# Convolution and retention branches emitted in turn by two generators, with one diagonal buffer and a split PSUM ring

## The chip, the cores and the metric

The kernel runs on all 8 cores of one Trainium2 chip. Each core takes two of the 16 sequences (4,096 tokens) and works alone; there is no traffic between cores. The metric is the device time in microseconds of the slowest core.

## The reference

One encoder block. After a layer norm, one wide projection feeds two branches: a gated causal depthwise convolution of width 31, and a chunked retention of 4 heads. They are merged by gates and normalised, and a feed-forward part follows.

```python
h = layer_norm(x, ln0_g, ln0_b)
z = h @ w_in[i]
cv, cg, q, k, v, g, ga, gb = jnp.split(z, SPLIT_IDX, axis=-1)
u = cv * jax.nn.sigmoid(cg)
u = causal_depthwise_conv(u, conv_dw_w[i], conv_dw_b[i])
u = jax.nn.silu(layer_norm(u, conv_ln_g[i], conv_ln_b[i]))
y_conv = u @ w_conv_o[i] + b_conv_o[i]
q = rotary(q.reshape(bsz, seq, RET_HEADS, RET_DK), positions)
k = rotary(k.reshape(bsz, seq, RET_HEADS, RET_DK), positions) * (RET_DK ** -0.5)
r = head_group_norm(chunk_retention(q, k, v, log_gamma), ret_gn_g[i])
y_ret = (jax.nn.silu(g) * r) @ w_ret_o[i]
mix = jax.nn.sigmoid(ga + b_gate[i, 0]) * y_conv + jax.nn.sigmoid(gb + b_gate[i, 1]) * y_ret
h = layer_norm(DEEPNORM_ALPHA * h + mix @ w_out[i], ln1_g[i], ln1_b[i])
```

Behind it come the FFN (up, causal width-3 convolution, silu gate, down), a gated per-layer embedding, and the last layer norm.

## The kernel before

**Tiling.** The tokens of a core are cut into 8 blocks of 512 (`for blk in range(nblk)`, L476). Within a block features lie on the 128 partitions and the 512 tokens on the free axis, so that most matmuls are 128x128 by 128x512. Weights are cast to bf16 once, in a prologue that stores them to HBM, and are then streamed through a ring of four SBUF slots (`wload`, L446, tile WR).

**Order.** Every operation is appended to its engine's own list (`Sched.op`, L88). An engine runs its list strictly in that order; between engines only the data dependencies found at append time (`_waits`, L54) make semaphore waits. So the order in which the Python code emits work is the order of each queue.

**A block** goes through these stages:

- Input norm and transposes (L483 to L510), and the rotary angles, worked out on DVE and ACT into CS (L520 to L541).
- Stage B, the convolution branch (L551 to L602). Eight projections of cg with a sigmoid into FC (L561) and eight of cv multiplied by it into U (L570), in two halves; two features share a weight load. Then, for each of 8 feature tiles f, DVE builds 31 diagonal matrices in DG (L574, two buffers `g = f % 2`), TensorE runs 31 matmuls against shifted views of U (L580), and ACT reads the result three times, into FA, BA and RTT (L581 to L583). `ln_stats` (L586) sums over features with ones-matmuls, a square root on ACT and a reciprocal on DVE (L465); `ln_norm` and a Silu fill BA (L587 to L589). Four pairs of a gate projection and the output projection follow (L590 to L602).
- Stage C, the retention branch (L607 to L691), head by head: q and k projections with six DVE operations each for the rotation (L608 to L621); V and G projections (L622 to L634); eight transposes of K and four scaled copies into KZ (L635 to L640). Then four chunks `tti`: scores `psc`, masked by DVE into SD (L669), the output `py` (L672 to L674), two state products `pk` which DVE adds to SF (L678) and ACT copies to SBF (L679); `g1` takes the statistics of `py` on DVE with a square root on ACT, `g2` makes ACT read `py` into RN, `g3` multiplies RN by the gate. Finally four groups `e4` of transposes through the bank PSB, each copied to RTT by ACT (L688 to L691).
- The merge (L692), w_out and norm 1, the FFN up part (L739), PLE and down (L781), norm 2, and the output.

PSUM has seven banks `PSF` in one ring (`next_ps`, L321) for everything, and PSB for bf16 transposes. U and the tiles of a head (QT, KT, KZ, VV, SD, RB) are views of the same SBUF tile HID, so the profile calls them all HID; RTT, FC and FA serve both branches one after the other.

Of the kernel before, what the change touches and what calls it, by code (L numbers as in the profile page):

```python
# [15 lines left out]
TB = 512  # L16
# [244 lines left out]
def build_nc(nblk=NBLK, stop=None):  # L261
# [17 lines left out]
    with contextlib.ExitStack() as st:  # L279
# [29 lines left out]
        DG = sb("DG", [128, 2, 31, 128], BF16)  # L309
# [68 lines left out]
        bUH, bDG = Buf("uh"), [Buf("dg0"), Buf("dg1")]  # L378
# [7 lines left out]
        U = HID[:, 0:8 * 542].rearrange("p (f t) -> p f t", f=8)  # L386
# [55 lines left out]
        alias_barrier(bstg_b, bU + hid_groups["head"] + bHID)  # L442
# [33 lines left out]
        for blk in range(nblk):  # L476
# [74 lines left out]
            for f in range(8):  # L551
                cp(U[:, f, 0:30], UH[:, f, :], [bUH], [bU[f]])
            for half in range(2):
                for cpair in range(2):
                    W, bW = wload("w_in", 4 + half * 2 + cpair)
                    for q in range(2):
                        fi = cpair * 2 + q
                        pb, bpb = next_ps()
                        for kt in range(8):
                            mm(pb[:], W[:, kt, q * 128:(q + 1) * 128], HB[:, kt, :], kt == 0, kt == 7, [bW, bHB[kt]], [bpb])  # L560
                        act(FC[:, fi, :], pb[:], AF.Sigmoid, [bpb], [bFC[fi]])  # L561
                for cpair in range(2):
                    W, bW = wload("w_in", half * 2 + cpair)
                    for q in range(2):
                        fi = cpair * 2 + q
                        f = half * 4 + fi
                        pb, bpb = next_ps()
                        for kt in range(8):
                            mm(pb[:], W[:, kt, q * 128:(q + 1) * 128], HB[:, kt, :], kt == 0, kt == 7, [bW, bHB[kt]], [bpb])
                        tt(U[:, f, 30:542], pb[:], FC[:, fi, :], ALU.mult, [bpb, bFC[fi]], [bU[f]])  # L570
            o_cdw, _ = PCOLS["cdw"]
            for f in range(8):
                g = f % 2
                S.op("dve", (lambda g_, f_: lambda e: e.tensor_tensor(  # L574
                    out=DG[:, g_, :, :], in0=IDB[:].unsqueeze(1).broadcast_to([128, 31, 128]),
                    in1=PAR[:, o_cdw + f_ * 31:o_cdw + (f_ + 1) * 31].unsqueeze(2).broadcast_to([128, 31, 128]), op=ALU.mult))(g, f),
                    [bID, bPAR], [bDG[g]])
                pb, bpb = next_ps()
                for kk in range(31):
                    mm(pb[:], DG[:, g, kk, :], U[:, f, kk:kk + 512], kk == 0, kk == 30, [bDG[g], bU[f]], [bpb])  # L580
                act(FA[:, f, :], pb[:], AF.Identity, [bpb, bPAR], [bFA[f]], bias=pc("cdb", f))  # L581
                act(BA[:, f, :], pb[:], AF.Square, [bpb, bPAR], [bBA[f]], bias=pc("cdb", f))
                act(RTT[:, f, :], pb[:], AF.Identity, [bpb, bPAR], [bRTT[f]], bias=pc("cdb", f))  # L583
            for f in range(8):
                cp(UH[:, f, :], U[:, f, 512:542], [bU[f]], [bUH])
            ln_stats(RTT, bRTT, BA, bBA)  # L586
            for f in range(8):  # L587
                ln_norm(FA, bFA, f)
                act(BA[:, f, :], FA[:, f, :], AF.Silu, [bFA[f], bPAR], [bBA[f]], bias=pc("clb", f), scale=pc("clg", f))  # L589
            for mp in range(4):  # L590
                Wg, bWg = wload("w_in", 32 + mp)
                Wc, bWc = wload("w_conv_o", mp)
                for q in range(2):
                    m = mp * 2 + q
                    pg, bpg = next_ps()
                    for kt in range(8):
                        mm(pg[:], Wg[:, kt, q * 128:(q + 1) * 128], HB[:, kt, :], kt == 0, kt == 7, [bWg, bHB[kt]], [bpg])
                    act(FC[:, q, :], pg[:], AF.Sigmoid, [bpg, bPAR], [bFC[q]], bias=pc("bg0", m))
                    pb, bpb = next_ps()
                    for kt in range(8):  # L600
                        mm(pb[:], Wc[:, kt, q * 128:(q + 1) * 128], BA[:, kt, :], kt == 0, kt == 7, [bWc, bBA[kt]], [bpb])
                    stt(FA[:, m, :], pb[:], pc("bco", m), FC[:, q, :], ALU.add, ALU.mult, [bpb, bPAR, bFC[q]], [bFA[m]])  # L602

            if stop == 'B':
                break
            alias_barrier(bU, hid_groups["head"])
            for h in range(H):  # L607
                for which, (dst, bdst, cbase) in enumerate(((QT, bQT, 8 + h), (KT_, bKT, 12 + h))):  # L608
                    W, bW = wload("w_in", cbase)
                    pa, bpa = next_ps()  # L610
                    pbb, bpbb = next_ps()
                    for kt in range(8):
                        mm(pa[:], W[:, kt, 0:128], HB[:, kt, :], kt == 0, kt == 7, [bW, bHB[kt]], [bpa])
                    for kt in range(8):
                        mm(pbb[:], W[:, kt, 128:256], HB[:, kt, :], kt == 0, kt == 7, [bW, bHB[kt]], [bpbb])
                    tt(RT[:, 0, :], pa[:], COS, ALU.mult, [bpa, bCS], [bRT[0]])
                    tt(RT[:, 1, :], pbb[:], SIN, ALU.mult, [bpbb, bCS], [bRT[1]])
                    tt(dst[:, 0, :], RT[:, 0, :], RT[:, 1, :], ALU.subtract, [bRT[0], bRT[1]], [bdst])
                    tt(RT[:, 0, :], pbb[:], COS, ALU.mult, [bpbb, bCS], [bRT[0]])
                    tt(RT[:, 1, :], pa[:], SIN, ALU.mult, [bpa, bCS], [bRT[1]])  # L620
                    tt(dst[:, 1, :], RT[:, 0, :], RT[:, 1, :], ALU.add, [bRT[0], bRT[1]], [bdst])  # L621
                for part in range(2):  # L622
                    Ws = [wload("w_in", (16 if part == 0 else 24) + 2 * h + c2) for c2 in range(2)]
                    for tti in range(4):
                        pb, bpb = next_ps()
                        for c2 in range(2):
                            W, bW = Ws[c2]
                            for kt in range(8):
                                mm(pb[:, c2 * 256:(c2 + 1) * 256], HB[:, kt, tti * 128:(tti + 1) * 128], W[:, kt, :], kt == 0, kt == 7,
                                   [bW, bHB[kt]], [bpb])  # L630
                        if part == 0:
                            act(VV[:, tti, :], pb[:], AF.Copy, [bpb], [bVV])
                        else:
                            act(FC[:, tti, :], pb[:], AF.Silu, [bpb], [bFC[tti]])  # L634
                for tti in range(4):  # L635
                    for d in range(2):
                        tr(PSB[:, (tti * 2 + d) * 128:(tti * 2 + d + 1) * 128], KT_[:, d, tti * 128:(tti + 1) * 128], IDB[:],
                           [bKT, bID], [bPSB])
                for tti in range(4):
                    act(KZ[:, tti, :], PSB[:, tti * 256:(tti + 1) * 256], AF.Copy, [bPSB, bPAR], [bKZ], scale=pc("zs", h))  # L640
                pys = {}

                def g1(tti):
                    c0 = 64 + tti * 16
                    bsm = bSMR[tti]
                    py, bpy = pys[tti]
                    S.op("dve", (lambda p_, c_: lambda e: e.bn_stats(out=SMALL[:, c_:c_ + 6], in_=p_[:]))(py, c0), [bpy], [bsm])  # L647
                    S.op("dve", (lambda c_: lambda e: e.bn_aggr(out=SMALL[:, c_ + 6:c_ + 8], in_=SMALL[:, c_:c_ + 6]))(c0), [bsm], [bsm])
                    act(SMALL[:, c0 + 8:c0 + 9], SMALL[:, c0 + 7:c0 + 8], AF.Sqrt, [bsm, bPAR], [bsm], bias=pc("epsx", h))

                def g2(tti):
                    c0 = 64 + tti * 16
                    bsm = bSMR[tti]
                    py, bpy = pys[tti]
                    rn = tti % 2
# [4 lines left out]
                def g3(tti):  # L660
                    rn = tti % 2
                    tt(RB_[:, tti, :], RN[:, rn, :], FC[:, tti, :], ALU.mult, [bRN[rn], bFC[tti]], [bRB])

                for tti in range(4):
                    tsl = slice(tti * 128, (tti + 1) * 128)
                    psc, bpsc = next_ps()
                    for d in range(2):
# [199 lines left out]
```

How the kernel before makes its waits and increments, by code:

```python
                def body(eng):  # L139
                    for i, o in enumerate(self.ops[engname]):
                        for (key, val, kind) in o["waits"]:
                            if kind == "c":
                                eng.wait_ge(sems[key][val % NS], cum[key][val])
                            else:
                                eng.wait_ge(sems[key], val)
                        if o["fn"] is None:
                            continue
                        ins = o["fn"](eng)
                        if o["inc"] is not None:
                            ins.then_inc(sems[o["inc"][0]], o["inc"][1])
                        elif o["need"]:
                            ins.then_inc(sems[engname][i % NS], 1)
```

## Time and profile before

| | us |
|---|---|
| two timed runs | 6118.73 and 6444.15, median 6281.44 |
| the profiled execution, its time | 6072.88 |
| its span, first to last instruction, slowest core | 6071.2 |
| spans of the 8 cores | 6055.4 to 6071.2 |
| TensorE (PE) busy | 3904.6, 64% |
| VectorE (DVE) busy | 2753.4, 45% |
| ScalarE (ACT) busy | 2093.3, 34% |
| mean granted TensorE clock | 0.836 to 0.838 of full speed |

The profile's engines are PE (matmul), PEld (weight load, which runs beside PE), DVE, ACT and SP, whose queue issues the DMAs. A row of the timeline gives a start, a length, the engine, the line and the tiles; in brackets stands how long that engine was idle just before and what ended the idle time. Most instructions carry the line of a helper (L333 for matmuls, L344 for activations), so the tile names tell them apart. The eight blocks repeat each other; the block whose stage B runs from 1912 us on is the one that is read below. At the full clock (2.4 GHz) 128x512 matmuls follow each other every 0.216 us, at the half clock (1.2 GHz) every 0.427 us.

### The profile page before, as it was taken

The numbers are of one execution on the slowest core, as the hardware profiler recorded it, in microseconds if no ns is written. First come the engines' busy times: TensorE is split into PE (matmuls) and PEld (weight loads), VectorE is DVE, ScalarE is ACT, GpSimd is POOL, SyncE is SP. The second block draws the span as 40 slices with busy tenths as digits, with TensorE's granted clock in tenths as the row PEclk, the third lists the DMA queues.
The fourth block names the chain that finished last, engine by engine and source line by source line (L and its number), as shares of the span: only waits on it lengthen the run. The fifth ranks groups of instructions, "written<-read, shape, count | busy, mean of one in ns | idle before, by whom it ended". The sixth has DMA issues, their size and how long they took to land.

```text
span 6071.2 us, 61462 instructions; the slowest of 8 cores (6055.4 to 6071.2 us)
## 1 busy us (share of the span) xinstructions
PE 3904.6 (64%) x18688; PEld 1881.5 (31%) x18688; DVE 2753.4 (45%) x4886; ACT 2093.3 (34%) x3448; POOL 0.2 (0%) x4
## 2 busy tenths in 40 slices
PE   0006677586775768677775867767675867757686
PEld 0002332233332433234322343223332343323332
DVE  1215437353464436453374435553373433644354
ACT  1112334324333333333343333333343333433333
POOL 0000000000000000000000000000000000000000
PEclk9999779797897869877787878978797877978798
DMA  9992223221232113212223112222132222321132
GB/s 311 326 320 86 70 73 100 80 71 58 85 109 76 62 50 115 80 55 86 81 89 94 59 62 91 87 71 70 63 108 73 68 70 77 103 83 52 59 106 85
DMA packets 162226, 586.57 MB, mean 97 GB/s; under 512 B 17648, under 2 KB 26480, under 8 KB 151408
## 3 DMA queue, kind: packets, MB, share of 16 engines
q1 hardware_dynamic: 161904, 582.64, 29.5%
q8 instruction: 158, 2.59, 0.2%
q14 instruction: 164, 1.34, 0.1%
HBM read 516.51 MB, written 66.06 MB: 96 GB/s over the span
## 4 chain that ended last, share of the span: by engine, by line
PE 47%; DVE 26%; DMA 10%; ACT 9%; issue 8%; DVEq 1%; SPq 0%; ACTq 0%
PE PS L333 45%; DVE FA L356 10%; DVE HID L347 3%; DVE HT L347 2%; DVE SF L356 2%; DMA WR<-w_ffn_down_bf 2%; ACT HT L344 2%; ACT HID L344 1%; DMA HT<-w_in 1%; DVE FA L347 1%; DVE SMALL L647 1%; DMA FA<-w_in 1%; ACT RN L344 1%; PE PSB L336 1%; ACT RTT L344 1%
## 5 line engine op out<-in xcount | busy, mean ns | idle before, releaser
L333 PE MATMUL PS<-BA,WR 128*128 128x512 bf16 x4352 | 1065.9, 391 | 376.7 <-DVE BA L359 137.4
L333 PE MATMUL PS<-BB,WR 128*128 128x512 bf16 x3072 | 787.2, 416 | 70.6 <-DMA WR<-w_in_bf 60.3
L333 PEld LDWEIGHTS PS<-BA,WR 128*128 128x128 bf16 x4352 | 415.9, 99 | 1004.7 <-issue 574.9
L356 DVE SCALAR_TENSOR_TENSOR FA<-PS,PAR,FA 128x511 f32<-128x511 f32 x704 | 525.5, 746 | 59.8 <-ACT FA L344 21.7
L336 PE MATMUL PS<-IDF,XS 128*128 128x128 f32 x256 | 62.1, 424 | 720.5 <-ACT XS L344 720.5
L344 ACT ACTIVATE FA<-PS,PAR 128x512 f32<-128x512 f32 x416 | 316.6, 761 | 510.8 <-PE PS L333 441.6
L333 PEld LDWEIGHTS PS<-BB,WR 128*128 128x128 bf16 x3072 | 322.7, 106 | 495.8 <-issue 196.8
L333 PE MATMUL PS<-HID,DG 128*128 128x512 bf16 x1984 | 447.6, 389 | 43.1 <-DVE DG L574 43.1
L333 PE MATMUL PS<-HID 128*128 128x512 bf16 (+1 forms) x640 | 224.9, 435 | 372.2 <-ACT RN L344 211.9
L333 PE MATMUL PS<-WR,BB 128*128 128x256 bf16 x4096 | 452.4, 273 | 0.0
L333 PEld LDWEIGHTS PS<-WR,BB 128*128 128x128 bf16 x4096 | 400.8, 98 | 53.2
L333 PE MATMUL PS<-HID,WR 128*128 128x512 bf16 x1408 | 341.4, 402 | 97.1 <-DMA WR<-w_ffn_down_bf 97.1
L574 DVE TENSOR_TENSOR DG<-IDB,PAR 128x3968 bf16<-128x3968 bf16 x64 | 273.9, 4290 | 137.9 <-PE PS L333 137.9
L356 DVE SCALAR_TENSOR_TENSOR SF<-SF,PS 128x512 f32<-128x512 f32 x256 | 164.6, 684 | 290.1 <-PE PS L333 290.0
L333 PEld LDWEIGHTS PS<-HID,DG 128*128 128x128 bf16 x1984 | 195.9, 99 | 294.8 <-issue 70.1
L347 DVE TENSOR_TENSOR RT<-PS,CS 128x512 f32<-128x512 f32 x256 | 168.0, 688 | 262.6 <-PE PS L333 252.3
L347 DVE TENSOR_TENSOR FC<-PS,FC 128x512 f32<-128x512 f32 x128 | 88.6, 692 | 435.2 <-PE PS L333 308.2
L344 ACT ACTIVATE SBF<-SF 128x512 bf16<-128x512 f32 x256 | 157.0, 629 | 357.7 <-DVE SF L356 356.5
L336 PEld LDWEIGHTS PS<-IDF,XS 128*128 128x128 f32 x256 | 50.2, 223 | 730.9 <-issue 730.9
L344 ACT ACTIVATE FC<-PS,PAR 128x512 f32<-128x512 f32 x192 | 130.9, 682 | 398.2 <-PE PS L333 397.9
L344 ACT ACTIVATE BB<-HT 128x512 bf16<-128x512 f32 x128 | 80.7, 630 | 541.7 <-DVE HT L347 464.3
L344 ACT ACT_TABLE_LOAD x145 | 186.0, 1283 | 228.3 <-DVE RT L356 81.5
(91 smaller groups left out, 4069.8 us busy)
## 6 DMA issues: line engine op xcount, KB each, us to landing
WR<-w_in_bf SPq DMA_DIRECT2D x320, 512.0 KB, 3.7
WR<-w_ffn_up_bf SPq DMA_DIRECT2D x176, 512.0 KB, 3.6
WR<-w_ffn_down_bf SPq DMA_DIRECT2D x128, 352.0 KB, 3.1
WR<-w_ret_o_bf SPq DMA_DIRECT2D x64, 512.0 KB, 4.0
FA<-w_in SPq DMA_DIRECT2D x20, 1024.0 KB, 12.1
HT<-w_in SPq DMA_DIRECT2D x20, 1024.0 KB, 12.3
w_in_bf<-HID SPq DMA_DIRECT2D x40, 512.0 KB, 9.1
XS<-x SPq DMA_DIRECT2D x32, 512.0 KB, 3.5
```

The source lines that it names most:

```text
L333: S.op("pe", lambda e: e.matmul(out, lhsT=lhsT, rhs=rhs, start=start, stop=stop), r, w)
L336: S.op("pe", lambda e: e.transpose(out, in_, ident), r, w)
L344: S.op("act", lambda e: e.activation(out=out, in_=in_, func=func, **kw), r, w)
L347: S.op("dve", lambda e: e.tensor_tensor(out=out, in0=in0, in1=in1, op=op), r, w)
L356: S.op("dve", lambda e: e.scalar_tensor_tensor(out=out, in0=in0, scalar=scalar, in1=in1, op0=op0, op1=op1), r, w)
L574: S.op("dve", (lambda g_, f_: lambda e: e.tensor_tensor(out=DG[:, g_, :, :], in0=IDB[:].unsqueeze(1).broadcast_to([128, 31, 128]), in1=PAR ...
L647: S.op("dve", (lambda p_, c_: lambda e: e.bn_stats(out=SMALL[:, c_:c_ + 6], in_=p_[:]))(py, c0), [bpy], [bsm])
```

## The change

Stages B and C become two generators, and the block's loop takes one step of each in turn until both are done. `stageB` has 29 steps: 8 pairs of projections, 8 convolutions, the statistics, 8 normalisations, 4 gate pairs. `stageC` has 16 steps per head, 64 in all: q, k, V, G, 4 copies to KZ, 4 chunks, 4 transposed groups. In a chunk the step ends after `g1`; `g2` and `g3` come with the next step. To let both branches be alive at once, U gets a tile of its own (UU), stage B gets its own gate tile FCB, and its bf16 copies go to RTT 8 to 15. DG loses its second buffer. The PSUM ring shrinks from seven banks to five everywhere, and `py` alternates between the two others.

```diff
-        DG = sb("DG", [128, 2, 31, 128], BF16)
+        DG = sb("DG", [128, 31, 128], BF16)
+        UU = sb("UU", [128, 8, 542], BF16)
+        FCB = sb("FCB", [128, 4, TB], F32)
...
-            i = ps_rr[0] % 7
+            i = ps_rr[0] % 5
             ps_rr[0] += 1
             return PSF[i], bPS[i]
+
+        def py_ps(t):
+            return PSF[5 + t % 2], bPS[5 + t % 2]
...
-        U = HID[:, 0:8 * 542].rearrange("p (f t) -> p f t", f=8)
+        U = UU
...
+            def stageB():
...
+                for f in range(8):
+                    g = 0
+                    S.op("dve", (lambda g_, f_: lambda e: e.tensor_tensor(
+                        out=DG[:, :, :], in0=IDB[:].unsqueeze(1).broadcast_to([128, 31, 128]),
+                        in1=PAR[:, o_cdw + f_ * 31:o_cdw + (f_ + 1) * 31].unsqueeze(2).broadcast_to([128, 31, 128]), op=ALU.mult))(g, f),
+                        [bID, bPAR], [bDG])
+                    pb, bpb = next_ps()
+                    for kk in range(31):
+                        mm(pb[:], DG[:, kk, :], U[:, f, kk:kk + 512], kk == 0, kk == 30, [bDG, bU[f]], [bpb])
+                    act(FA[:, f, :], pb[:], AF.Identity, [bpb, bPAR], [bFA[f]], bias=pc("cdb", f))
+                    act(BA[:, f, :], pb[:], AF.Square, [bpb, bPAR], [bBA[f]], bias=pc("cdb", f))
+                    act(RTT[:, 8 + f, :], pb[:], AF.Identity, [bpb, bPAR], [bRTT[8 + f]], bias=pc("cdb", f))
+                    yield
...
+                ln_stats(RTT[:, 8:16, :], bRTT[8:16], BA, bBA)
+                yield
+                for f in range(8):
+                    ln_norm(FA, bFA, f)
+                    act(BA[:, f, :], FA[:, f, :], AF.Silu, [bFA[f], bPAR], [bBA[f]], bias=pc("clb", f), scale=pc("clg", f))
+                    yield
...
+            def stageC():
...
+                        tt(SD[:, tti, :], psc[:, 0:128], MK[:, h, :], ALU.mult, [bpsc, bMK], [bSD])
+                        py, bpy = py_ps(tti)
...
+                        g1(tti)
+                        yield
+                        if tti >= 1:
+                            g2(tti - 1)
+                        if tti >= 2:
+                            g3(tti - 2)
+                    g2(3)
+                    g3(2)
+                    g3(3)
...
+            gens = [stageB(), stageC()]
+            while gens:
+                for g_ in list(gens):
+                    try:
+                        next(g_)
+                    except StopIteration:
+                        gens.remove(g_)
```

## Rows read from the trace of the kernel before

**Rows 1.** Windows, by stage: us, busy of each engine, PEclk, DMA share, GB/s
```profile
1943.00:2004.00 61.00, 55.68 (x250) 24.67 (x251) 36.20 (x17) 14.45 (x22) 0.00 (x0) 0.94 0.03 10
2004.00:2027.00 23.00, 9.32 (x31) 2.75 (x29) 14.35 (x18) 12.94 (x16) 0.00 (x0) 0.70 0.00 0
2106.00:2160.00 54.00, 34.72 (x214) 20.90 (x213) 21.03 (x44) 20.80 (x35) 0.00 (x0) 0.72 0.19 59
2351.00:2463.00 112.00, 85.92 (x362) 34.31 (x361) 94.82 (x199) 52.40 (x113) 0.00 (x0) 0.94 0.31 102
```

**Rows 2.** Waits of PE, whole span: total us, times, longest us
```profile
PE PS L333 <- ACT RN L344: 211.9, 64, 3.6
PE PSB L336 <- DVE HID L347: 167.4, 32, 5.5
PE PS L333 <- ACT BA L344: 101.7, 56, 8.4
PE PS L333 <- DVE DG L574: 43.1, 8, 5.4
```

**Rows 3.** Timeline of the eight convolutions of one block
```profile
1943.78 8.48 DVE L574 TENSOR_TENSOR DG<-IDB,PAR 128x3968 bf16<-128x3968 bf16 x2
1948.32 55.57 PE L333 MATMUL PS<-HID,DG 128*128 128x512 bf16 x248 [5.39 <-DVE DG L574]
1957.05 0.69 ACT L344 ACTIVATE FA<-PS,PAR 128x512 f32<-128x512 f32 x1 [20.22 <-PE PS L333]
1957.06 4.29 DVE L574 TENSOR_TENSOR DG<-IDB,PAR 128x3968 bf16<-128x3968 bf16 x1 [4.79 <-PE PS L333]
1958.61 0.69 ACT L344 ACTIVATE RTT<-PS,PAR 128x512 bf16<-128x512 f32 x1
1963.76 4.29 DVE L574 TENSOR_TENSOR DG<-IDB,PAR 128x3968 bf16<-128x3968 bf16 x1 [2.42 <-PE PS L333]
```

**Rows 4.** Timeline of head 0: projections, chunks, transposes, start of head 1
```profile
2053.14 7.07 PE L333 MATMUL PS<-BB,WR 128*128 128x512 bf16 x32
2074.47 0.28 PE L333 MATMUL PS<-HID 128*128 128x128 bf16 x2
2075.40 0.38 PE L333 MATMUL PS<-HID 128*128 128x512 bf16 x1 [0.66 <-DVE HID L347]
2085.70 0.37 PE L333 MATMUL PS<-HID 128*128 128x128 bf16 x2 [3.29 <-ACT RN L344]
2086.62 0.59 PE L333 MATMUL PS<-HID 128*128 128x512 bf16 x1 [0.55 <-DVE HID L347]
2088.66 1.29 DVE L356 SCALAR_TENSOR_TENSOR SF<-SF,PS 128x512 f32<-128x512 f32 x2 [2.19 <-PE PS L333]
2090.66 0.18 DVE L648 BATCH_NORM_AGGREGATE SMALL<-SMALL 128x2 f32<-128x6 f32 x1
2091.28 0.78 ACT L344 ACTIVATE RN<-PS,SMALL 128x512 f32<-128x512 f32 x1
2100.95 0.58 PE L336 MATMUL PSB<-IDB,HID 128*128 128x128 bf16 x4 [5.54 <-DVE HID L347]
2102.37 0.59 PE L336 MATMUL PSB<-IDB,HID 128*128 128x128 bf16 x4 [0.84 <-ACT RTT L344]
2105.59 8.73 PE L333 MATMUL PS<-BB,WR 128*128 128x512 bf16 x32
2159.40 5.89 PE L333 MATMUL PS<-BB,WR 128*128 128x512 bf16 x17
```

**Rows 5.** Timeline of the convolution's layer norm and the first gate
```profile
2003.72 1.67 PE L333 MATMUL PS<-RTT,ONB 128*128 128x512 bf16 x7
2011.54 3.35 DVE L465 RECIPROCAL ST<-ST 128x512 f32<-128x512 f32 x1 [2.19 <-ACT ST L344]
2014.81 11.22 DVE L347 TENSOR_TENSOR FA<-FA,ST 128x512 f32<-128x512 f32 x16
2018.62 1.29 PE L333 MATMUL PS<-BA,WR 128*128 128x512 bf16 x2 [8.41 <-ACT BA L344]
2027.02 1.28 ACT L344 ACT_TABLE_LOAD   x1
2028.31 0.69 ACT L344 ACTIVATE FC<-PS,PAR 128x512 f32<-128x512 f32 x1
```

**Rows 6.** Timeline of stage B's start: first projections and first sigmoids
```profile
1912.58 30.35 PE L333 MATMUL PS<-BB,WR 128*128 128x512 bf16 x128 [9.36 <-DMA WR<-w_in_bf]
1926.16 2.07 ACT L344 ACTIVATE FC<-PS 128x512 f32<-128x512 f32 x4
```

More of the change, by code:

```diff
@@ L377, in build_nc @@
         bBB = [Buf("bb%d" % f) for f in range(8)]
-        bUH, bDG = Buf("uh"), [Buf("dg0"), Buf("dg1")]
+        bUH, bDG = Buf("uh"), Buf("dg")
+        bFCB = [Buf("fcb%d" % f) for f in range(4)]
         bRTT = [Buf("rtt%d" % i) for i in range(16)]
@@ L441, in build_nc @@
         alias_barrier(bstg_f, bHT)
-        alias_barrier(bstg_b, bU + hid_groups["head"] + bHID)
+        alias_barrier(bstg_b, hid_groups["head"] + bHID)
         wr_rr = [0]
@@ L550, in build_nc @@
                         S.op("dve", (lambda h_, d_: lambda e: e.memset(SBF[:, h_, d_, :], 0.0))(h, d), [], [bSB[h][d]])
[L551 to L555, printed above, removed]
-                    for q in range(2):
-                        fi = cpair * 2 + q
+            def stageB():
+                for f in range(8):
+                    cp(U[:, f, 0:30], UH[:, f, :], [bUH], [bU[f]])
+                for half in range(2):
+                    for cpair in range(2):
+                        W, bW = wload("w_in", 4 + half * 2 + cpair)
+                        for q in range(2):
+                            fi = cpair * 2 + q
+                            pb, bpb = next_ps()
+                            for kt in range(8):
+                                mm(pb[:], W[:, kt, q * 128:(q + 1) * 128], HB[:, kt, :], kt == 0, kt == 7, [bW, bHB[kt]], [bpb])
+                            act(FCB[:, fi, :], pb[:], AF.Sigmoid, [bpb], [bFCB[fi]])
+                        yield
+                    for cpair in range(2):
+                        W, bW = wload("w_in", half * 2 + cpair)
+                        for q in range(2):
+                            fi = cpair * 2 + q
+                            f = half * 4 + fi
+                            pb, bpb = next_ps()
+                            for kt in range(8):
+                                mm(pb[:], W[:, kt, q * 128:(q + 1) * 128], HB[:, kt, :], kt == 0, kt == 7, [bW, bHB[kt]], [bpb])
+                            tt(U[:, f, 30:542], pb[:], FCB[:, fi, :], ALU.mult, [bpb, bFCB[fi]], [bU[f]])
+                        yield
+                o_cdw, _ = PCOLS["cdw"]
+                for f in range(8):
[4 more added lines that the diff above has]
+                        [bID, bPAR], [bDG])
+                    pb, bpb = next_ps()
+                    for kk in range(31):
[4 more added lines that the diff above has]
+                    yield
+                for f in range(8):
+                    cp(UH[:, f, :], U[:, f, 512:542], [bU[f]], [bUH])
+                ln_stats(RTT[:, 8:16, :], bRTT[8:16], BA, bBA)
+                yield
+                for f in range(8):
+                    ln_norm(FA, bFA, f)
+                    act(BA[:, f, :], FA[:, f, :], AF.Silu, [bFA[f], bPAR], [bBA[f]], bias=pc("clb", f), scale=pc("clg", f))
+                    yield
+                for mp in range(4):
+                    Wg, bWg = wload("w_in", 32 + mp)
+                    Wc, bWc = wload("w_conv_o", mp)
+                    for q in range(2):
+                        m = mp * 2 + q
+                        pg, bpg = next_ps()
+                        for kt in range(8):
+                            mm(pg[:], Wg[:, kt, q * 128:(q + 1) * 128], HB[:, kt, :], kt == 0, kt == 7, [bWg, bHB[kt]], [bpg])
+                        act(FCB[:, q, :], pg[:], AF.Sigmoid, [bpg, bPAR], [bFCB[q]], bias=pc("bg0", m))
@@ L571, in build_nc @@
[L571 to L623, printed above, removed]
-                    for tti in range(4):
[L625 to L655, printed above, removed]
-                    S.op("dve", (lambda c_: lambda e: e.reciprocal(out=SMALL[:, c_ + 8:c_ + 9], in_=SMALL[:, c_ + 8:c_ + 9]))(c0), [bsm], [bsm])
-                    stt(SMALL[:, c0 + 9:c0 + 10], SMALL[:, c0 + 6:c0 + 7], -1.0, SMALL[:, c0 + 8:c0 + 9], ALU.mult, ALU.mult, [bsm], [bsm])
-                    act(RN[:, rn, :], py[:], AF.Identity, [bpy, bsm], [bRN[rn]], bias=SMALL[:, c0 + 9:c0 + 10], scale=SMALL[:, c0 + 8:c0 + 9])
[L660 to L667, printed above, removed]
-                        mm(psc[:, 0:128], KT_[:, d, tsl], QT[:, d, tsl], d == 0, d == 1, [bKT, bQT], [bpsc])
-                    tt(SD[:, tti, :], psc[:, 0:128], MK[:, h, :], ALU.mult, [bpsc, bMK], [bSD])
-                    py, bpy = next_ps()
-                    pys[tti] = (py, bpy)
-                    mm(py[:], SD[:, tti, :], VV[:, tti, :], True, False, [bSD, bVV], [bpy])
-                    for d in range(2):
-                        mm(py[:], QT[:, d, tsl], SBF[:, h, d, :], False, d == 1, [bQT, bSB[h][d]], [bpy])
-                    for d in range(2):
-                        pk, bpk = next_ps()
-                        mm(pk[:], KZ[:, tti, d * 128:(d + 1) * 128], VV[:, tti, :], True, True, [bKZ, bVV], [bpk])
-                        stt(SF[:, h, d, :], SF[:, h, d, :], GC[h], pk[:], ALU.mult, ALU.add, [bSF[h][d], bpk], [bSF[h][d]])
-                        act(SBF[:, h, d, :], SF[:, h, d, :], AF.Copy, [bSF[h][d]], [bSB[h][d]])
-                    g1(tti)
-                    if tti >= 1:
-                        g2(tti - 1)
-                    if tti >= 2:
-                        g3(tti - 2)
-                g2(3)
-                g3(2)
-                g3(3)
-                for e4 in range(4):
-                    for tti in range(4):
-                        tr(PSB[:, tti * 128:(tti + 1) * 128], RB_[:, tti, e4 * 128:(e4 + 1) * 128], IDB[:], [bRB, bID], [bPSB])
-                    act(RTT[:, h * 4 + e4, :], PSB[:, 0:512], AF.Copy, [bPSB], [bRTT[h * 4 + e4]])
```

91 lines of the change are left out of this document (80 added, 11 removed).

## Prediction

> **What bounds the kernel now.** I read the page's busy times first, then the waits of PE, then the windows and the timeline of one block. PE is the engine with the longest work. It is idle mostly in a few places of each block. The windows show them [rows 1]: the convolutions keep PE busy for 55.7 of 61 us at a clock of 0.94; the layer norm behind them for 9.3 of 23 us at 0.70; a head of the retention for 34.7 of 54 us at 0.72. FFN up is the only stage with DVE as the bound (94.8 of 112 us). The waits name what the change could hide [rows 2]: the retention's chunks wait for RN (211.9 us in all), its transposes for the gated product (167.4), the gate projections for the normalised BA (101.7). For the diagonals PE waits only once in a block (5.39 us, 8 times, 43.1 in all), because DG has two buffers: while one convolution runs, DVE builds the next matrix.
>
> **Where the numbers of a step come from.** A diagonal build takes 4.29 us of DVE, and PE starts 4.54 us after a build starts (1943.78 to 1948.32) [rows 3]. The 248 matmuls of 8 convolutions last 55.4 us; later builds are 6.70 us apart, so a convolution at full clock is 6.70 and the first one, which follows the 5.39 us of idle time, is 8.55: about 9 matmuls at the half clock, 1.9 us more [rows 3]. A chunk at the full clock [rows 4]: `py` starts 0.93 after the scores; the two `pk` follow, and the SF update starts 1.1 after `py` (three matmuls of 0.216, and 0.5 for the first `pk` to arrive); the half-clock chunk shows 2.04 for that. From the SF start to the end of the aggregation are 2.1 us.
>
> **The convolution steps, B9 to B16, beside head 0's chunks and transposes.** With one DG buffer a build can't start before the last matmul of the convolution before, and in DVE's queue it stands behind the chunk emitted in between. So PE's queue reads conv, scores, py, pk, next conv, and DVE's reads SD, SF, statistics, next build. Nothing of one branch covers the other there; the waits add up. After a convolution's end:
>
> - chunks 0 and 1: 0.93 + 1.13 + 2.10 to the end of the chunk on DVE, 4.54 for build and start: 8.70 us to the next convolution.
> - chunks 2 and 3: `py` has two banks, so it also waits for RN of two chunks ago. That read is emitted in this step, and in ACT's queue behind the three reads of the convolution. They start 0.15 after its end and 0.78 apart [rows 3], RN (0.78) follows, so `py` starts at 3.4 instead of 0.93: 11.2 us.
> - B13: RN of chunks 2 and 3 stand behind the convolution's reads, and the build behind both gated products: it starts at about 4.95, plus 4.54: 9.5 us.
> - the last two gaps: only transposes (0.58) lie between: 0.18 + 4.54 = 4.72 us each.
>
> These are 2x8.70 + 2x11.2 + 9.5 + 2x4.72 = 58.7 us of gaps. After each PE has been idle 4 us or more at a stretch, so I let every convolution begin at the half clock, as the first does: 8x8.55 = 68.4. With the first build: 4.5 + 68.4 + 58.7 = 131.7 us. Before, the same work took 59.9 (1943.78 to 2003.72) [rows 3, 5] and, for head 0 from its scores to its last transpose, 31.0 (2074.47 to 2105.4) [rows 4]: 90.9. **Change: +40.8 us per block.** With every convolution but the first at the full clock it would be 13.1 less, +27.7.
>
> **The norm and gate steps, B17 to B29, beside head 1.** Before: 49.4 us (2003.72 to 2053.14) plus head 1's 53.8 (2105.59 to 2159.40) [rows 4, 5], 103.2. After, from the last convolution's end: 4.4 to the end of the statistics matmuls; q and k projections run while DVE waits for the square root. Then DVE has in its queue the reciprocal to 5.35, the q rotation (six operations, 4.2), one normalisation (11.22/8 = 1.4) [rows 5], the k rotation, seven more normalisations: done 25.1 after the statistics. PE has q, k, V and G, 21 us [rows 4], and stalls some 2.5 us for banks that the rotations still hold, 23.9 with K's transposes. KZ's copies stand in ACT's queue among the Silus, and `pk` of chunk 0 waits for them until about 29.6. Gate pair 0 brings PE to 38.7 (half clock at its start); three steps of 6.9 for a gate pair, 1.75 to `py` and 1.1 for its matmuls (9.7) and one last pair to 67.8; the tail to the first transposes 4.0 (before 5.54 of idle time), and 4.8 for four groups. 4.4 + 76.6 = 81.0. **Change: -22.2 us.** Here the interleaving does what it says: DVE's norm chain and the chunk's statistics lie under projections.
>
> **The first steps, B1 to B8, beside head 0's projections.** PE's work is the same (30.35 + 21). But the first sigmoid can't run before the rotary sines: it starts at 1926.16, 13.6 after the first matmul [rows 6]. Seven banks last 7x1.73 + 1.9 = 14.0 us, five last 10.5; the first bank comes free at 14.2 (the first sigmoid's 0.6 behind its start). PE stalls 3.7 us, and 1.9 more by the half clock after it: **+5.6** (at least 3.2, where before already stalls a little, at most 6).
>
> **Heads 2 and 3** run alone as before. Their scores no longer wait for a bank that RN must free (3.29 us) [rows 4]; `py` still does, so chunks 2 and 3 gain about 0.9 and 0.8 us each: **-3.5 for two heads**.
>
> **At nothing.** UU and FCB only remove dependencies. Five banks in FFN up: DVE needs 2.5 us per bank (112 us for 44), so four filled ones still cover PE's 1.9 us; without that cover each missed fill costs under 1 us. In the merge, w_out and down stages a bank is read within 1.5 us. The order of weight loads in SP's queue is that of PE's use, in both kernels, and no load falls into B9 to B16. Table loads on ACT: sigmoid, Silu and sqrt alternate more, by my count 23 instead of 18 per block, 6.4 us of ACT, which has slack in every step.
>
> The price of a switch is that of a row: a load of 1.28 us, with the next activation 1.29 after its start [rows 5]. The Trainium skill (ScalarE: Activation LUTs, sections What ACT_TABLE_LOAD costs and Table sets) puts a switch at about 2.66 us with a drain, and asks to batch calls by table set, which this change undoes; the row shows no drain behind the load. By the row the sum has nothing for it, by the page it would have the price of the last rival below.
>
> **The sum.** 40.8 - 22.2 + 5.6 - 3.5 = +20.7 us per block, 166 us for 8. Against the profiled execution (6072.9) that gives 6239. The lowest timed run shown is 46 us above it (6118.7), the median of the two is 6281.4 and the other run 6444.2; a timed run should therefore lie nearer 6285, and I give the middle, **6260**.
>
> **Rivals.**
>
> - *The clock holds (not slower).* If the gaps don't drop PE to the half clock, 13.1 + 1.9 + 1.9 us per block go: +3.8, 30 us in all, 6103 on the profiled basis. For it: PE is not wholly idle in the gaps. Against: in the chunks before, with idle stretches of 2 to 3 us only, matmuls are at half speed, and one idle stretch of 5.39 was enough. It decides (under 2%, 15.2 us per block) once three of the seven later convolutions start warm. Chance 0.17.
> - *The chunks really lie under the convolutions (faster).* If builds and chunk waits were hidden, B9 to B16 would be PE's work alone, about 70 us, and the sum -41 per block, 5745. It needs a build ahead of its convolution, which one buffer excludes. With half of it, -20 per block, 5910. Chance 0.08.
> - *The norm steps hide nothing.* ACT's queue mixes Silu, V, G and KZ copies; if these hold up the banks at each step, the 22.2 are not gained: +43 per block, 6416. For it: my own schedule already has KZ late by 3 us. Against: PE has 21 us of work that needs only early banks. Chance 0.12.
> - *Late sigmoids.* A gate step holds two table switches, one for the chunk's square root and one for the pair's sigmoids. If each cost twice the row's 1.28 us, ACT would reach the second sigmoid's end some 9.3 us after the pair's start (2.4 to the aggregation, 2x2.56, the root and two sigmoids 1.8), past the pair's 6.9, and hold up the next mask by 2.4 us: 3 times in 8 blocks, 58 us, 6297. Against: the row's 1.29. The page named above stands for it. Chance 0.05.
>
> **How the numbers follow.** The forecast case has 0.58. Its own range comes from 10 to 33 us per block: 6153 to 6379. The whole range leaves out the faster case and part of the clock case, and takes in the norm case and the distance between timed runs: 6130 to 6450. Within 2% (121 us, about what a measurement of this kernel can tell) is the clock case and the low end of the forecast: 0.22. Faster 0.08, slower 0.70.
>
> **What would show it.** PE should wait for DG about 64 times instead of 8, 4 to 7 us each, 300 us or more in all. The waits for BA should nearly vanish, those for RN should fall. Convolutions should be 15 to 20 us apart for chunks and about 13 in the last steps, with a clock near 0.75 there instead of 0.94. Table loads: about 185 instead of 145. A clock of 0.9 in the convolutions, or waits for DG under 150 us, would make the prediction wrong.

## The result

| | before | after |
|---|---|---|
| timed runs, median | 6167.7 us (10 runs, 6070.7 to 6444.2) | 6469.4 us (12 runs, 6255.2 to 6693.3) |
| profiled execution, span | 6071.2 us | 6253.3 us |
| PE waits for DG | 43.1 us, 8 times | 345.1 us, 64 times |
| table loads on ACT | 145 | 185 |

The change makes the kernel slower: the ratio of the times is 1.031, with a 95% interval of 1.024 to 1.038. In many executions of either kernel the cores of one die, or of both, are granted a lower clock and take several per cent longer; the ratio leaves those out, the medians hold them, and that is why the two medians lie further apart than the ratio says. The difference of the profiled spans, 182 us, is the one that is explained here: 22.8 us for each of the 8 blocks.

The waits of PE in the kernel after, whole span (total us, times, longest us), answer to [rows 2]:

```profile
PE PS L338 <- DVE DG L583: 345.1, 64, 6.5
PE PS L338 <- ACT RN L349: 181.8, 63, 3.4
PE PSB L341 <- DVE HID L352: 155.2, 32, 5.4
PE PS L338 <- ACT FCB L349: 37.9, 8, 8.9
```

The wait for DG has multiplied by eight. The wait for the normalised BA (101.7 us before) is gone from the list, and the one for RN has fallen from 211.9 to 181.8. The wait for the sigmoids, 9.3 us in 5 times before (there in FC), is now 37.9 us, once in every block.

The same block, cut by the stages of the change (windows of the kernel after: busy time and count of each engine, PEclk, DMA share, GB/s), answers to [rows 1]:

```profile
2024.00:2157.20 133.20, 78.24 (x283) 31.28 (x290) 48.18 (x49) 26.05 (x41) 0.00 (x0) 0.76 0.01 4
2157.20:2238.40 81.20, 62.10 (x356) 34.22 (x360) 40.73 (x70) 43.90 (x63) 0.00 (x0) 0.96 0.28 91
2238.40:2341.90 103.50, 67.30 (x422) 41.94 (x425) 41.75 (x88) 41.13 (x68) 0.00 (x0) 0.73 0.18 62
```

The first window is the convolutions beside head 0's chunks: PE is busy for 78 of 133 us, at a clock of 0.76 where the convolutions alone had 0.94. The second is the norm and gate steps beside head 1: PE is busy for 62 of 81 us at 0.96, where norm and head alone had 0.70 to 0.72. The third is heads 2 and 3.

Against the same work before:

| steps | before, us | after, us | difference | forecast |
|---|---|---|---|---|
| B1 to B8, head 0's projections | 52.5 | 59.0 | +6.5 | +5.6 |
| B9 to B16, head 0's chunks and transposes | 90.9 | 133.2 | +42.3 | +40.8 |
| B17 to B29, head 1 | 103.2 | 81.2 | -22.0 | -22.2 |
| heads 2 and 3 | 108.8 | 103.5 | -5.3 | -3.5 |
| sum | | | +21.5 | +20.7 |

The stages behind them (merge to output) moved by less than 1 us each: from the first matmul of FFN up to the first one of PLE, for example, 123.8 before and 124.1 after. What is left of the 22.8, 1.3 us per block, does not lie in those stages, which over all eight blocks differ by under 4 us in sum; it lies in blocks that lose more than this one. In blocks 0 and 4, the first of a sequence, DVE clears UH, SF and SBF with 17 memsets (530.07 to 538.97 in block 0, some 9 us). The kernel before has them too, but there q's rotation comes over 100 us later; now the rotation stands right behind them, and PE waits 6.87 and 4.92 us for it. From the first matmul to the first build are 64.1 and 64.7 us in these two blocks against 58.4 to 59.0 in blocks 1 to 3, 5 and 6. Set against the same blocks before, that is 5.4 us more in each, 1.3 per block over eight. Why block 0 loses another 6 us in the later steps, and block 7 some 6 less than the others, stays open.

The timeline of the kernel after shows how a pair of steps goes (start us, length us, engine, line; in brackets the idle time before and what ended it). Convolution 0, chunk 0, convolution 1:

```profile
2024.01 4.28 DVE L583 TENSOR_TENSOR DG<-IDB,PAR 128x3968 bf16<-128x3968 bf16 x1
2037.60 0.27 PE L338 MATMUL PS<-HID 128*128 128x128 bf16 x2
2038.41 0.38 PE L338 MATMUL PS<-HID 128*128 128x512 bf16 x1 [0.55 <-DVE HID L352]
2039.54 1.28 DVE L361 SCALAR_TENSOR_TENSOR SF<-SF,PS 128x512 f32<-128x512 f32 x2 [1.28 <-PE PS L338]
2041.64 4.26 DVE L583 TENSOR_TENSOR DG<-IDB,PAR 128x3968 bf16<-128x3968 bf16 x1
2046.04 9.00 PE L338 MATMUL PS<-UU,DG 128*128 128x512 bf16 x31 [6.39 <-DVE DG L583]
...
2072.10 0.27 PE L338 MATMUL PS<-HID 128*128 128x128 bf16 x2
2074.50 0.77 ACT L349 ACTIVATE RN<-PS,SMALL 128x512 f32<-128x512 f32 x1
2075.42 0.38 PE L338 MATMUL PS<-HID 128*128 128x512 bf16 x1 [3.05 <-ACT RN L349]
2078.71 4.26 DVE L583 TENSOR_TENSOR DG<-IDB,PAR 128x3968 bf16<-128x3968 bf16 x1
...
2117.59 4.28 DVE L583 TENSOR_TENSOR DG<-IDB,PAR 128x3968 bf16<-128x3968 bf16 x1
2117.81 0.58 PE L341 MATMUL PSB<-IDB,HID 128*128 128x128 bf16 x4 [4.75 <-DVE HID L352]
2130.69 4.29 DVE L583 TENSOR_TENSOR DG<-IDB,PAR 128x3968 bf16<-128x3968 bf16 x1 [8.82 <-PE PS L338]
2135.13 2.15 PE L338 MATMUL PS<-UU,DG 128*128 128x512 bf16 x6 [4.32 <-DVE DG L583]
```

The convolution ends, the scores start at 2037.60, the mask lets `py` start 0.81 later, SF follows, and only at 2041.64, right behind the statistics, does DVE build the next diagonals, while PE stands idle for 6.39 us. For chunks 2 and 3 `py` waits another 2.5 us for RN, which ACT writes from 2074.50 on, behind three reads of the convolution. The build of B14 (2117.59) stands behind both gated products, and the last two builds wait for nothing but the convolution's end (8.82 us of DVE idle).

### The profile page after: what moved, and what is told of

It is laid out like the page before. It is cut to its first block, busy times and chain, and to the rows that moved or that the text cites. A ratio compares the mean times of both kernels' runs of the same rounds, so it can differ in the third digit from the quotient of the medians.

```text
span 6253.3 us, 60727 instructions; the slowest of 8 cores (6234.0 to 6253.3 us)
## 1 busy us (share of the span) xinstructions
PE 3920.7 (63%) x18384; PEld 1899.0 (30%) x18688; DVE 2741.6 (44%) x4886; ACT 2126.2 (34%) x3488; POOL 0.2 (0%) x4
## 4 chain that ended last, share of the span: by engine, by line
PE 46%; DVE 27%; DMA 9%; ACT 8%; issue 8%; DVEq 1%; SPq 0%; ACTq 0%
PE PS L338 45%; DVE FA L361 10%; DVE DG L583 4%; DVE HID L352 3%; DVE HT L352 2%; DMA WR<-w_ffn_down_bf 2%; ACT HT L349 2%; DMA HT<-w_in 1%; DVE SF L361 1%; DMA FA<-w_in 1%; ACT RN L349 1%; ACT HID L349 1%; PE PSB L341 1%; ACT RTT L349 1%; DVE SMALL L666 1%
## 5 line engine op out<-in xcount | busy, mean ns | idle before, releaser
L338 PE MATMUL PS<-BA,WR 128*128 128x512 bf16 x4272 | 1045.0, 388 | 315.2 <-ACT ZHT L349 172.5
L338 PE MATMUL PS<-UU,DG 128*128 128x512 bf16 x1936 | 564.2, 457 | 350.4 <-DVE DG L583 345.1
L338 PEld LDWEIGHTS PS<-UU,DG 128*128 128x128 bf16 x1984 | 219.5, 113 | 691.5 <-issue 545.7
L338 PE MATMUL PS<-HID 128*128 128x512 bf16 (+1 forms) x616 | 187.1, 393 | 278.3 <-ACT RN L349 181.8
L349 ACT ACT_TABLE_LOAD x185 | 237.4, 1283 | 278.3 <-PE PS L338 85.5
L361 DVE SCALAR_TENSOR_TENSOR HT<-HT,PS 128x512 f32<-128x512 f32 x128 | 88.1, 688 | 376.5 <-PE PS L338 376.5
```

The costliest lines, as they stand in the source:

```text
L338: S.op("pe", lambda e: e.matmul(out, lhsT=lhsT, rhs=rhs, start=start, stop=stop), r, w)
L349: S.op("act", lambda e: e.activation(out=out, in_=in_, func=func, **kw), r, w)
L361: S.op("dve", lambda e: e.scalar_tensor_tensor(out=out, in0=in0, scalar=scalar, in1=in1, op0=op0, op1=op1), r, w)
```

## The experiments

The theory that the prediction stands on: each queue runs in the order in which it was filled, so a build that is emitted behind a chunk, which is itself emitted behind a convolution, can't cover or be covered; buffer and order both matter. The first rival: the missing second buffer alone. The second: interleaving costs by itself, through PSUM banks, ACT or the clock.

### Two buffers, same order

```diff
-        DG = sb("DG", [128, 31, 128], BF16)
+        DG = sb("DG", [128, 2, 31, 128], BF16)
...
-                    g = 0
+                    g = f % 2
```

The second buffer does not fit beside UU and FCB. Here, and in every experiment below that has two buffers in the interleaved kernel, the output staging OS is therefore a view of FA, which is free at that point of a block. The view was not run alone; with it the stretch from norm 2 to the next block lasts 35.5 to 36.5 us in the kernel with builds ahead, 36.3 to 37.3 in the kernel before, so no cost of it shows.

> The changed kernel with DG's second buffer given back (f % 2) and nothing else moved in the order; to make room the output staging tile is a view of FA. Queue-order theory: a build stands in DVE's queue behind the chunk that is emitted between two convolutions, and the chunk behind the convolution, so the second buffer frees only the two builds that have nothing but transposes ahead of them (B15, B16): 2 x (4.3 of waiting + 1.9 of half clock) = 12.4 us per block, about 100 us less than the changed kernel, ratio to the kernel before 1.01 to 1.02. PE still waits for DG some 48 times, 240 to 280 us. Rival, the missing buffer alone is the cause: PE waits for DG only 8 times, 43 us as before the change, the time falls by 300 us or more to 5950 or less, ratio 0.98 or less.

Measured: ratio 1.013 (1.011 to 1.016), profiled span 6154.7 us. Waits of PE with two buffers:

```profile
PE PS L338 <- DVE DG L583: 276.5, 48, 6.6
PE PS L338 <- ACT RN L349: 185.1, 64, 3.4
```

48 of the 64 waits are still there. The builds start at 1996.58, 2014.33, 2031.73, 2051.53 and 2072.45, as far apart as with one buffer (17.8, 17.4, 19.8, 20.9 us); only the last ones run ahead. Giving back what the change took away returns 98 us of 182. The missing buffer alone is thus half of the loss and not the cause of all of it, and the first rival falls.

### The build emitted ahead

```diff
+                build(0)
                 for f in range(8):
                     g = f % 2
-                    S.op("dve", (lambda g_, f_: lambda e: e.tensor_tensor(
...
+                    if f < 7:
+                        build(f + 1)
                     pb, bpb = next_ps()
```

> As the run with two buffers, but the build for f+1 is emitted ahead of convolution f, so that it stands in DVE's queue ahead of the chunk. Queue-order theory: builds lie wholly under convolutions; between two convolutions only the chunk's own wait is left, 2.0 us for chunks 0 and 1, 4.5 for chunks 2 and 3 (RN behind the convolution's three reads on ACT), 5.5 for the tail, 0.4 for transposes. B9 to B16 take 79 to 85 us instead of 133: 48 to 54 less per block, 5820 to 5870 us, ratio to before 0.958 to 0.967; waits for DG 43 us, 8 times. Rival, interleaving costs by itself through clock, ACT and PSUM: the kernel stays within 2% of before, 6000 or more.

Measured: ratio 0.965 (0.962 to 0.968), span 5851.4 us. Waits of PE, then its timeline around chunks 0, 2 and 3, then the window of B9 to B16, all of the kernel with builds ahead:

```profile
PE PS L338 <- ACT RN L349: 184.7, 64, 3.3
PE PS L338 <- DVE DG L583: 42.9, 8, 5.5
...
1932.92 0.27 PE L338 MATMUL PS<-HID 128*128 128x128 bf16 x2
1933.74 0.38 PE L338 MATMUL PS<-HID 128*128 128x512 bf16 x1 [0.55 <-DVE HID L352]
1934.82 6.87 PE L338 MATMUL PS<-UU,DG 128*128 128x512 bf16 x31
...
1950.12 0.27 PE L338 MATMUL PS<-HID 128*128 128x128 bf16 x2
1953.49 0.38 PE L338 MATMUL PS<-HID 128*128 128x512 bf16 x1 [3.10 <-ACT RN L349]
1954.57 6.87 PE L338 MATMUL PS<-UU,DG 128*128 128x512 bf16 x31
...
1964.60 0.38 PE L338 MATMUL PS<-HID 128*128 128x512 bf16 x1 [3.05 <-ACT RN L349]
1965.86 8.37 PE L338 MATMUL PS<-UU,DG 128*128 128x512 bf16 x31
...
1920.00:2001.70 81.70, 64.78 (x289) 28.53 (x290) 48.04 (x49) 26.05 (x41) 0.00 (x0) 0.94 0.02 7
```

With both buffers in place, one operation moved in DVE's queue takes the waits for DG back to one per block. From the scores to the next convolution are 1.9 us instead of 8.4 at chunk 0. Five of the eight convolutions of this block take 6.87 us, at the full clock; the other three take 8.3 to 8.5: the first, behind 5.32 us of idle time, and those behind chunk 3 (3.05 us idle) and the tail (5.10). The steps take 81.7 us instead of 133.2, at a clock of 0.94 instead of 0.76. The interleaved kernel is now 3.5% faster than the one before, so the second rival falls too: interleaving as such does not cost.

### One buffer without interleaving

```diff
-        DG = sb("DG", [128, 2, 31, 128], BF16)
+        DG = sb("DG", [128, 1, 31, 128], BF16)
...
-                g = f % 2
+                g = 0
```

This is an edit of the kernel before.

> The kernel before with only one DG buffer, no interleaving. Queue-order theory: with nothing else in the queues each build after the first costs PE its 4.72 us between convolutions, and the half clock after it 1.9: 7 x 6.6 = 46 us per block, 370 us, 6440, ratio 1.061. If the clock holds through gaps of 4.5 us: 33 us per block, 264 us, ratio 1.043. PE waits for DG 64 times, about 290 us. Rival, the buffer's loss is small and the change's cost lies in the order alone: ratio under 1.02.

Measured: lowest time 6457.2 us against 6067.0 of before in the same comparison, 1.064, without an interval. The span is 6455.2 us, 384 longer, 48 per block. Waits of PE, and two of its convolutions:

```profile
PE PS L333 <- DVE DG L574: 300.4, 64, 5.4
...
2094.28 9.11 PE L333 MATMUL PS<-HID,DG 128*128 128x512 bf16 x30 [4.55 <-DVE DG L574]
2107.94 9.11 PE L333 MATMUL PS<-HID,DG 128*128 128x512 bf16 x31 [4.55 <-DVE DG L574]
```

Part of the matmuls behind every such gap run at the half clock: on all eight cores a convolution behind 4.5 to 4.7 us of idle time takes 8.55 to 9.39 us instead of 6.87. Of the 48 us, 32 are the seven new gaps (300.4 less 43.1 us, by 8) and the rest is the clock behind them. Single buffering without interleaving thus costs more than the whole change did, above all because the change has the 22 us of the norm and gate steps to set against it; in the convolution steps alone the change loses 42.3 us, where this kernel loses 48. The case that the clock holds (1.043) is excluded.

### Five banks and two, without interleaving

```diff
-            i = ps_rr[0] % 7
+            i = ps_rr[0] % 5
...
+        def py_ps(t):
+            return PSF[5 + t % 2], bPS[5 + t % 2]
...
-                    py, bpy = next_ps()
+                    py, bpy = py_ps(tti)
```

> The kernel before with the PSUM ring cut to five banks and py alternating between the two others, nothing else. Theory: heads gain 2.6 us each, since the scores don't wait for RN (10.6 per block), stage B's start loses 5.6 (five banks filled before the first sigmoid), nothing elsewhere: -5 us per block, -40 us, ratio 0.993. Rival, five banks cost in FFN up or elsewhere: ratio above 1.005, with longer waits for ZHT and a longer FFN up stage than 112 us.

Measured: lowest time 6068.4 us against 6067.0, no difference. It was run once more, for its waits and its timeline.

> The same kernel as the one with five banks and no other change, for a readable profile. Heads should be 2.6 us shorter each and stage B's start 5.6 us longer, -5 us per block by that; the first timing gave no difference to before, so 5 us per block must be lost elsewhere: by the theory nowhere, by the rival in FFN up (waits for ZHT, stage longer than 112 us).

Measured: ratio 1.002 (0.998 to 1.007), span 6067.8 us. I had expected 0.993. Waits of PE, then the start of stage B:

```profile
PE PS L336 <- ACT RN L347: 200.9, 64, 3.5
PE PS L336 <- ACT ZHT L347: 168.9, 266, 1.7
...
1910.03 9.72 PE L336 MATMUL PS<-BB,WR 128*128 128x512 bf16 x39 [9.49 <-DMA WR<-w_in_bf]
1924.15 4.43 PE L336 MATMUL PS<-BB,WR 128*128 128x512 bf16 x10 [4.40 <-ACT FC L347]
```

PE fills five banks and then waits 4.4 us for the first sigmoid: from the first matmul to the first build are 36.7 us instead of 31.2, as expected. The heads gain less than I had put: the four together take 207.9 us (2057.48 to 2265.35) instead of 215.05, 7.2 us and not 10.6. From K's transposes to the next head's start each of them gains 1.6 to 1.8 us, as the prediction had it for heads 2 and 3, and not the 2.6 expected here; their projections differ by up to 1 us either way, with how long PE stays at the half clock, and by 0.3 in sum. Gain and loss nearly cancel. The waits for ZHT in FFN up grow (133.2 to 168.9 us) without making the stage longer: from the statistics of norm 1 to the down part are 138.1 to 139.7 us in its blocks, 138.4 to 139.2 before. DVE has the longest work there [rows 1].

### The step of stage C ends after g2 and g3

```diff
                         g1(tti)
-                        yield
                         if tti >= 1:
                             g2(tti - 1)
                         if tti >= 2:
                             g3(tti - 2)
+                        yield
```

On the kernel with builds ahead:

> As the run with builds ahead, and in stage C the step ends after g2 and g3 instead of after g1, so that RN of the chunk before is emitted ahead of the next convolution's three ACT reads. Queue-order theory: chunks 2 and 3 wait for their mask alone (0.55 us instead of 3.1), the tail behind B13 shrinks from 5.1 to about 4.2, and the gate pairs' chunks lose 1 us of waiting each: 8 us less per block than with builds ahead, 64 us, about 5790 us, ratio to before 0.953 to 0.957; PE's waits for RN fall from 185 to about 125 us. Rival, RN's 3.1 us come from the two py banks themselves, whatever the order: no gain, 5854, ratio 0.965.

It was run twice; for the second run:

> The kernel with builds ahead and the late step end once more, for an interval on its ratio: 0.950 to 0.955 by its first timing (5770 against 6065 to 6075).

Measured: 5770 us in the first comparison, where I had put 5790, and in the second a ratio of 0.9525 (0.950 to 0.955). Waits of PE (total, times, longest), then its timeline at chunk 2 and at the tail:

```profile
PE PS L338 <- DVE HID L352: 109.6, 96, 2.3
PE PS L338 <- ACT RN L349: 101.2, 32, 3.4
...
1934.96 0.27 PE L338 MATMUL PS<-HID 128*128 128x128 bf16 x2
1935.89 0.38 PE L338 MATMUL PS<-HID 128*128 128x512 bf16 x1 [0.66 <-DVE HID L352]
1956.87 0.38 PE L341 MATMUL PSB<-IDB,HID 128*128 128x128 bf16 x4 [4.02 <-DVE HID L352]
```

Half of the waits for RN are gone (32 instead of 64): those of heads 0 and 1, which have stage B between their chunks. Chunk 2 waits 0.66 us where it waited 3.10. There the wait came from the place of the RN read in ACT's queue and not from the number of `py` banks. The waits for RN fall further than expected (101 us, not 125), and part of the surplus is clock: with builds ahead the convolution behind chunk 2 begins at the full clock in 45 of 64 cases (eight blocks, eight cores) and the one behind chunk 3 in 25, while here all of them do, which is worth 1.5 us per block, 12 in all.

On the changed kernel, with one buffer:

> The changed kernel (one DG buffer) with the step of stage C ending after g2 and g3. Queue-order theory: the 11.2 us behind convolutions 2 and 3 fall to 8.7 plus the 0.3 to 1.0 us of DVE work that now stands ahead of the build, the build after the tail starts 0.7 earlier, gate pairs gain 1 us twice: about 5.5 us per block, 44 us in all, ratio to before 1.02 to 1.026 instead of 1.031. Rival as in the run with builds ahead: 1.031 or more.

Measured: ratio 1.024 (1.021 to 1.027), 6214 us. Builds start 17.3, 17.5, 18.0, 19.3 and 16.9 us apart, where the changed kernel has 17.6, 17.4, 19.7, 20.9 and 17.9. The term for RN in the prediction's sum is thus real and worth some 40 us: the profiled spans are 37 us apart, 6215.9 and 6253.3, though the intervals of the two ratios overlap. PE's waits for RN fall by 84 us, from 181.8 to 97.7, and those for DG grow by 25, from 345.1 to 369.7: without the second buffer a shorter chunk only moves PE sooner to its wait for the build, which now has `g2` and `g3` ahead of it.

### Interleaving only the norm and gate steps

```diff
-            gens = [stageB(), stageC()]
+            gb = stageB()
+            for _ in range(16):
+                next(gb)
+            gens = [gb, stageC()]
```

The other parts are those of the kernel with builds ahead.

> As the run with builds ahead, but stage B runs its first 16 steps (projections, convolutions) alone and stage C is taken in turn only from the statistics on. Theory: what interleaving gains lies in the norm and gate steps and is 22 us per block; projections and convolutions gain little, as PE is full there. Per block 36.8 + 59.9 + 81.2 + 3 x 51.7 = 333 us instead of 355.6 before: -22.6, 181 us in all, 5890, ratio 0.970, within 1% of the run with builds ahead. Rival, the chunks under the convolutions carry the gain: 0.985 or more.

Measured: ratio 0.974 (0.969 to 0.978), 5904 us, span 5915.6. From the statistics to the next head are 82.5 us (1985.26 to 2067.71), within 1.3 us of the changed kernel's 81.2. So most of what interleaving gives here, 2.6 of 3.5%, comes from the 13 steps behind the convolutions. Laying chunks between convolutions adds the last 51 to 64 us (by lowest times and by spans), once the builds are out of the way.

### The first sigmoids ahead of the sines

```diff
-            gens = [stageB(), stageC()]
+            gb, gc = stageB(), stageC()
+            next(gb)
+            next(gb)
...
+            next(gc)
+            next(gc)
+            gens = [gb, gc]
```

The "..." stands for the rotary angles, moved here unchanged. The rest is the kernel with the late step end.

> As the run with builds ahead and the late step end, but the rotary angles are emitted behind the first two steps of stage B, so that the four sigmoids stand ahead of both sines on ACT; then two steps of stage C, then in turn as before. Theory: PE's stall at the start of each block (4.3 us for FCB, and the half clock behind it) goes: 5.6 us per block, 45 us in all, about 5725 us, ratio to before 0.941 to 0.946, no wait for FCB of more than 1 us. Rival, PE is held there by the rotation's operands (the wait only moves to RT): no gain, 5770, 0.950.

Measured: ratio 0.950 (0.945 to 0.955), 5755.7 us, and 5757.4 in another run, against 5769.5 to 5771.9 of the kernel without this edit. I had expected 45 us and got about 15 by the lowest times, which the intervals of the two kernels, overlapping as they do, don't show to be a gain. Timeline of ACT, DVE and PE at a block's start:

```profile
1859.43 0.63 ACT L349 ACTIVATE CS<-RT 128x512 f32<-128x512 f32 x1 [4.88 <-DVE RT L361]
1862.78 1.29 DVE L352 TENSOR_TENSOR RT<-PS,CS 128x512 f32<-128x512 f32 x2
1864.21 3.56 PE L338 MATMUL PS<-BB,WR 128*128 128x512 bf16 x8 [3.66 <-DVE RT L352]
```

The wait for the sigmoids is gone, but PE then fills its banks with q and k and waits 3.66 us for the rotation, which can't start before the second sine (1859.43). The stall moved from one reader of the banks to another, as the rival had it. What gain there is lies in blocks 0, 4 and 7: from the first matmul to the first build they take 58.8, 59.2 and 58.3 us where the kernel without the edit (its second run) has 64.0, 64.0 and 63.5; the other blocks take 56.5 to 57.6 against 57.4 to 58.5. In blocks 0 and 4 the memsets now stand ahead of the angles in DVE's queue and no longer between them and q's rotation; for block 7 I have no cause. This is the lowest time of the study, 5.0% under the kernel before.

## Why the prediction was right and where it was wrong

**The direction and the mechanism were right.** PE waits for DG 64 times, as forecast. The builds start 17.6, 17.4, 19.7, 20.9, 17.9, 13.1 and 13.1 us apart; the sum had 17.25, 17.25, 19.75, 19.75, 18.05, 13.27 and 13.27. The 20.9 differs from the 19.7 before it because chunk 3's own matmuls fell to the half clock (2.04 us from `py` to SF instead of 1.20) and the convolution ahead of it took 0.37 us more. The table of stages above shows each term of the sum beside its measured size; no term is off by more than 1.8 us per block, and the sum, 166 us, stands against 182 in the profiled spans, 9% short. The clock term was right in kind and a little small: the 512 convolutions of the eight cores take 8.4 to 9.3 us, 8.87 in the mean, instead of 8.55.

**The range was wrong at its upper end.** The timed median of the changed kernel, 6469.4 us, lies above 6450. The step that failed is the last one, from the sum to a timed run, where the prediction put 46 us (6239 to 6285) and gave 6260 as the middle. On the profiled basis its 6239 stands against 6255.2 us for that execution. But the timed runs of the changed kernel lie up to 438 us above it, and their median 214. Even the exact sum with 46 us gives some 6300, and the prediction's own sum with 214 us gives 6453, outside its range already. The mechanism had no part in this. Two runs of before, at 6119 and 6444, had already shown the spread, and I should have carried their median's distance from the profiled execution (6281 to 6073, 208 us) as a case of its own. That it would have come to 6447, so near, is luck: the ten runs of before in the table above have their median only 95 us above the profiled execution. There is a slip in the inner range too: 33 us per block give 6337 and not 6379.

**Heads 2 and 3** gained more than forecast, 5.3 us instead of 3.5. From K's transposes to the next head's start the two gain 3.7 us, as computed (3.08 and 3.15 us of waiting are left); the other 1.6 lie in their projections, where PE returned sooner to the full clock. The prediction had no term for that.

**B1 to B8** cost 6.5 instead of 5.6. PE's stall for FCB is 4.72 us, where I had 3.7: the first sigmoid starts 14.3 us after the first matmul (1979.29) and not 13.6, and the five banks are filled in 10.3 and not 10.5. From the kernel after:

```profile
1965.00 10.31 PE L338 MATMUL PS<-BB,WR 128*128 128x512 bf16 x39 [7.56 <-DVE RT L356]
1977.35 0.63 ACT L349 ACTIVATE CS<-RT 128x512 f32<-128x512 f32 x1 [5.24 <-DVE RT L361]
1980.03 4.42 PE L338 MATMUL PS<-BB,WR 128*128 128x512 bf16 x10 [4.72 <-ACT FCB L349]
```

**The norm and gate steps** went much as scheduled by hand: K's copies hold `pk` of chunk 0 back by 2.54 us, `py` of chunk 1 waits 1.17 for its mask, the tail 4.16. That the total comes out within 0.2 us (81.2 against 81.0) is in part luck: gate pair 0 was done 1.2 us sooner than scheduled, and the three steps behind it took 1.4 more, since `py` of chunks 2 and 3 waits 2.2 us for RN. From the timeline of PE in the kernel after:

```profile
2176.12 9.04 PE L338 MATMUL PS<-WR,BB 128*128 128x256 bf16 x80 [1.93 <-DVE RT L352]
2190.25 0.94 PE L338 MATMUL PS<-HID 128*128 128x512 bf16 x2 [2.54 <-ACT HID L349]
2200.72 0.38 PE L338 MATMUL PS<-HID 128*128 128x512 bf16 x1 [1.17 <-DVE HID L352]
2233.95 0.38 PE L341 MATMUL PSB<-IDB,HID 128*128 128x128 bf16 x4 [4.16 <-DVE HID L352]
```

The clock rival fell with the half-clock convolutions (9.00 us, and 9.11 in the kernel with one buffer and no interleaving). The rival of costly table switches fell as well: loads went from 145 to 185 as counted, at 1283 ns each, and behind every one of them the next activation starts 1.29 to 1.30 us after the load's start. In the second gate pair ACT ends the second sigmoid 6.5 us after the pair's start (2201.80 to 2208.28), where the rival had 9.3, and the gate steps last 9.4 to 10.5 us where it would have needed 12.

## What to carry to other kernels

Taking turns between two branches covers a wait only if, in each engine's queue, the work for the next step stands ahead of whatever waits for the current one. An operation that prepares the next step (a build, a cast, a load) must be emitted before the step that it could hide under, and needs the buffer to do so. When a buffer must go to make room, look first for a tile whose use does not overlap in time: here a staging tile of the output made the room. Interleave first where the profile shows PE idle (here the norm, 2.6% of the 3.5%), and where PE is full only once no wait stands between its steps.

## What the runs showed of the hardware

- The granted clock had two levels in these profiles, 1.0 and 0.5 of full speed (2.4 and 1.2 GHz). How long 31 matmuls of 128x512 took went with the longest idle stretch of PE just before them (3,584 convolutions, on the eight cores of the changed kernel's profile and of the profiles of the experiments on buffers, build order and step end). Where that stretch was 1.06 us or less, all 1,152 took 6.87 us. Where it was 3.04 to 3.10 us, 70 of 128 took 6.87 us and the others 8.3 to 8.8. Where it was 4.02 to 7.83 us, all 2,304 took 8.1 to 9.8 us, which is some 6 to 14 matmuls at the half clock.
- In all 330 table loads of the two kernels' profiles the next activation starts 1.29 to 1.30 us after the load's start, and 1.28 of these are the load itself.
- The mean granted clock is no measure of speed: it rose from 0.837 to 0.847 in the kernel that is 3% slower.
